# Weight chunks on ScalarE's queue, and output tiles between v tiles, in a four-layer encoder on eight cores

**Trace summary.** How to read it: one execution, slowest core, us unless ns; L and a number is a source line. 1 busy time by engine, 2 the same in 40 slices (tenths; PEclk the granted TensorE clock), 3 DMA queues, 4 the chain that set the end, 5 groups by cost and what they waited for, 6 DMA issues and landing times.

```text
span 3918.3 us, 80778 instructions; the slowest of 8 cores (3874.6 to 3918.3 us)
## 1 busy us (share of the span) xinstructions
PE 3698.3 (94%) x26574; PEld 2127.7 (54%) x26574; DVE 2366.9 (60%) x3835; ACT 1539.8 (39%) x3536; POOL 976.1 (25%) x1032
## 2 busy tenths in 40 slices
PE   6799999969999999999977999999999899999997
PEld 2455555635555555555534555555555455555554
DVE  4567666635667776666654644445555556676765
ACT  4344444423444444444344222222223234434342
POOL 0333333224444444444321111211000001111111
PEclk8899999989999999999988999999999999999998
DMA  8788888898877777878786555554333644444444
GB/s 258 153 201 201 193 200 192 202 256 198 182 176 170 171 167 175 188 176 189 173 188 186 137 123 132 137 145 127 102 100 96 183 165 136 135 158 128 160 136 167
DMA packets 440904, 652.35 MB, mean 166 GB/s; under 512 B 50992, under 2 KB 379056, under 8 KB 437936
## 3 DMA queue, kind: packets, MB, share of 16 engines
q1 hardware_dynamic: 373680, 586.34, 52.0%
q0 software_dynamic: 66816, 60.85, 13.1%
HBM read 609.63 MB, written 159.00 MB: 196 GB/s over the span
## 4 chain that ended last, share of the span: by engine, by line
PE 77%; DMA 10%; DVE 4%; issue 3%; SPq 2%; POOL 2%; ACT 2%; DVEq 0%; ACTq 0%; POOLq 0%
PE ps L393 45%; PE ps L407 18%; PE ps L528 6%; PE ps L482 5%; DMA asc<-uni 2%; DMA xw<-xr 2%; DMA xn<-xT 2%; DMA xr<-xw 2%; DMA uni<-stconv 1%; PE ps L375 1%; SPq L1635 1%; DVE big L1010 1%; PE ps L422 1%; PE ps L569 1%; POOL accl L1321 1%
## 5 line engine op out<-in xcount | busy, mean ns | idle before, releaser
L393 PE MATMUL ps<-h,win 128*128 128x384 bf16 x12672 | 2173.5, 328 | 58.7 <-DVE h L937 23.2
L393 PEld LDWEIGHTS ps<-h,win 128*128 128x128 bf16 x12672 | 1227.0, 98 | 911.1 <-issue 140.4
L1332 POOL TENSOR_TENSOR accn<-accn,sq 128x384 f32<-128x384 f32 x308 | 307.7, 999 | 2149.7 <-ACT sq L639 1281.3
L407 PE MATMUL ps<-ymA,wr 128*128 128x384 bf16 x4224 | 723.9, 327 | 6.9 <-DMA wr<-wq 6.9
L407 PEld LDWEIGHTS ps<-ymA,wr 128*128 128x128 bf16 x4224 | 410.2, 98 | 299.1 <-issue 33.9
L1363 POOL TENSOR_TENSOR uni<-par 128x1024 bf16<-128x1024 f32 x176 | 353.0, 2008 | 514.2 <-PE ps L482 514.2
L1010 DVE TENSOR_TENSOR_SCAN big<-big 128x399 f32<-128x399 f32 (+1 forms) x264 | 312.3, 1183 | 158.4 <-ACT hp L696 139.7
L639 ACT ACTIVATE sq<-xr 128x384 f32<-128x384 f32 x231 | 120.4, 522 | 605.3 <-DVE xr L953 597.3
L482 PE MATMUL ps<-uni 128*32 128x384 bf16 (+1 forms) x5632 | 276.7, 338 | 52.6 <-DMA uni<-asc 40.3
L953 DVE TENSOR_TENSOR xr<-ps,xr 128x384 f32<-128x384 f32 x264 | 146.2, 554 | 290.4 <-PE ps L407 201.1
L1058 DVE TENSOR_TENSOR accl<-accl,big 128x384 f32<-128x384 f32 x154 | 206.2, 1339 | 143.6 <-ACT big L739 135.8
(11 more groups left out here) (136 smaller groups left out, 3076.7 us busy)
## 6 DMA issues: line engine op xcount, KB each, us to landing
wr<-wq SPq DMA_DIRECT2D x376, 512.0 KB, 5.4
uni<-asc SPq DMA_DIRECT2D x640, 97.8 KB, 3.9
wq<-wst POOLq DMA_DIRECT2D x464, 128.0 KB, 7.1
xw<-xr SPq DMA_DIRECT2D x264, 192.0 KB, 5.6
xn<-xw SPq DMA_DIRECT2D x264, 192.0 KB, 4.2
xr<-xw SPq DMA_DIRECT2D x264, 192.0 KB, 4.5
xn<-xT SPq DMA_DIRECT2D x160, 192.0 KB, 5.3
win<-wq SPq DMA_DIRECT2D x60, 512.0 KB, 8.7
```

Of the source, the lines that this page charges most:

```text
L393: inst = e.matmul(bank(key, T), lhsT=win[:, sl, k * 256 + (ct % 2) * 128:k * 256 + (ct % 2) * 128 + 128], rhs=h[:, n % 2, k, :], start=(k ...
L407: inst = e.matmul(bank(key, T), lhsT=wr[:, s, k * 128:(k + 1) * 128], rhs=ym[:, k, :], start=(k == 0), stop=(k == 15))
L1332: e.tensor_tensor(out=accn[:, :], in0=accn[:, :], in1=sq[:, q % 2, :], op=ALU.add).then_inc(gps_sb.sem, gps_sb.add(("fsqd", q)))
```

**Timings so far.**

- times of 3 runs, us: 3913.44, 3917.82, 4530.26 (median 3917.82)
- profiled execution, us: 3919.88, span of its slowest core 3918.3
- spans of the other cores, us: 3874.6 to 3914.6
- busy share: TensorE 94%, VectorE 60%, ScalarE 39%, GpSimd 25%
- moved by DMA: 652 MB, 166 GB/s
- chain of waits: TensorE 77%, DMA 10%, VectorE 4%, issue 3%
- mean granted TensorE clock: 0.978 to 0.983

**Reference program.**

```python
def rmsnorm(x, g):
    xf = x.astype(jnp.float32)
    y = xf * lax.rsqrt(jnp.mean(xf * xf, axis=-1, keepdims=True) + RMS_EPS)
    return (y * g.astype(jnp.float32)).astype(x.dtype)
...
    for i in range(DEPTH):
        kind, j = i % N_MIXERS, i // N_MIXERS
        h = rmsnorm(x, norm_g[i])
        if kind == 0:
            p = h @ pool_in_w[j]                                   # (B,T,2E)
            u, z = p[..., :D_INNER], p[..., D_INNER:]
            y, st = pool_mixer(u, pool_hist[j], offset, pool_w[j], pool_scale[j])
            out = (y * jax.nn.silu(z)) @ pool_out_w[j]
...
        elif kind == 1:
            p = h @ conv_in_w[j]                                   # (B,T,3E)
            a, gl, z = p[..., :D_INNER], p[..., D_INNER:2 * D_INNER], p[..., 2 * D_INNER:]
            y, st = conv_mixer(a * jax.nn.sigmoid(gl), conv_hist[j], conv_w[j], conv_b[j],
                               conv_norm_g[j], conv_norm_b[j])
            out = (y * jax.nn.silu(z)) @ conv_out_w[j]
...
        else:
            p = h @ sgu_in_w[j]                                    # (B,T,3E)
            u, v, z = p[..., :D_INNER], p[..., D_INNER:2 * D_INNER], p[..., 2 * D_INNER:]
            y, st = sgu_mixer(u, v, sgu_w[j], sgu_b[j], sgu_norm_g[j], sgu_norm_b[j])
            out = (y * jax.nn.silu(z)) @ sgu_out_w[j]
...
        x = x + out
    return rmsnorm(x, final_g), ...
```

```python
    vn = layernorm(v, ng, nb)
    ...
    s = jnp.einsum('hij,bnjhc->bnihc', wm, vc) + jnp.transpose(bs[:, :L])[:, :, None]
    y = u * s.reshape(B, T, E)
```

**Change tried.** The functions `wait_stage`, `ring_loads`, `chunk_of`, `win_loads` and `step` move from SyncE's program to ScalarE's, where `step` is called after the work of each step. In the first group of a new layer, one more of the layer's chunks is allowed with each step; before, two more a step in the conv layer and all in the later ones. The first three row tiles of group 1 are asked for at step 0 of group 0, ahead of raw weights, not at step 4. In the gating layer, from its second group on, the eight v tiles of the second and third row block alternate with the eight output tiles as `V_OUT` says. VectorE's and ScalarE's programs follow that order.

```diff
+V_OUT = ((1, 0, (0,)), (1, 1, ()), (1, 2, (1,)), (1, 3, (2, 3)),
+         (2, 0, (4,)), (2, 1, (5,)), (2, 2, (6,)), (2, 3, (7,)))
...
         def gating(n):
...
+                vrows(n, 1, 1)
+                row_sum(n - 2)
+                out(n - 1, 0, 2, n)
+                out(n - 1, 1, 3, n)
+                vrows(n, 2, 4)
+                for m in range(2, 8):
+                    out(n - 1, m, 3 + m, n)
+                    if m == 4:
+                        shift(n)
             else:
                 vrows(n, 0, 0)
-            vrows(n, 1, 1)
-            row_sum(n - 2)
-            out(n - 1, 0, 2, n)
-            out(n - 1, 1, 3, n)
-            vrows(n, 2, 4)
-            for m in range(2, 8):
-                out(n - 1, m, 3 + m, n)
...
+                row_sum(n - 2)
+                for c, q, ms in V_OUT:
+                    vtile(n, c, q, 1 if c == 1 else 4)
+                    for m in ms:
+                        out(n - 1, m, 2 + m + (m > 1), n)
...
     def scalar(e):
         w = Waiter(e)
+        state = {"ring": 8, "win": set()}
+
+        def wait_stage(c):
+            i = STAGE_AT[c]
+            w.wait_ge(d_stage[i % 8], i)
+
+        def ring_loads(n, pos):
+
+            while state["ring"] < len(ring):
+                i = state["ring"]
+                if i >= NWR and ring_pos[i - NWR] >= (n, pos):
+                    break
+                w.wait_ge(mm_tile, ring[i - NWR][1])
+                wait_stage(ring[i][0])
+                e.dma_start(out=wr[:, i % NWR, :], in_=wq[ring[i][0]]).then_inc(
+                    d_wr[i % NWR].sem, d_wr[i % NWR].add(i, 16))
+                state["ring"] += 1
...
+        def win_loads(n, pos):
...
+            order = list(range(24)) if nl < 3 else list(range(8, 20))
+
+            order = order[:(8, 16, 6)[nl - 1] + (0 if g == GL else max(pos, 0))]
+            for sl in order:
...
+        def step(n, pos):
+            ring_loads(n, pos)
+            win_loads(n, pos)
...
+                if n or ct == 15:
+                    step(n, ct + 1)
...
+                step(n, st + 1)
             for i in range(5):
...
                 row_sq(n - 1, i)
+                step(n, 17 + i)
...
             vrows(n, 0)
-            vrows(n, 1)
+            step(n, 1)
+            if n == 2 * NG:
+                vrows(n, 1)
             row_rs(n - 2)
-            row_sq(n - 1, 0)
-            row_sq(n - 1, 1)
-            vrows(n, 2)
+            for m in (0, 1):
+                row_sq(n - 1, m)
+                step(n, m + 3)
+            vrows(n, 2 if n == 2 * NG else 1)
             for m in range(2, 8):
+                if m == 7 and n > 2 * NG:
+                    vrows(n, 2)
                 row_sq(n - 1, m)
+                step(n, m + 4)
...
+                step(n, 12 + ct)
...
     def vector(e):
...
             vstats(n, 0)
-            vstats(n, 1)
-            out(n - 1, 0)
-            out(n - 1, 1)
-            vstats(n, 2)
...
+            else:
+                for c, q, ms in V_OUT:
+                    vstat(n, c, q)
+                    if q == 3:
+                        vaggr(n, c)
+                    for m in ms:
+                        out(n - 1, m)
...
     def sync(e):
...
         def win_loads(n, pos):
...
-            if g == GL:
-                order = order[:(8, 16, 6)[nl - 1]]
-            elif nl == 1:
-                order = order[:10 + 2 * pos]
...
         def first_rows(s):
 
-            for j in {4: (0, 1, 2), 5: (3, 4), 6: (5, 6), 7: (7, 8), 8: (9, 10), 12: (11,), 13: (12, 13), 14: (14, 15)}.get(s, ()):
+            for j in {5: (3, 4), 6: (5, 6), 7: (7, 8), 8: (9, 10), 12: (11,), 13: (12, 13), 14: (14, 15)}.get(s, ()):
                 xn_load(1, j)
...
                 if n == 0:
+                    if s == 0:
+                        for j in range(3):
+                            xn_load(1, j)
                     for i in {0: (9, 10, 11, 12), 2: (13,), 4: (14, 15, 16), 5: (17,), 6: (18,), 8: (19,)}.get(s, ()):
                         first_load(i)
-                if n or s >= 14:
-                    step(n, s)
```

More of the change, by code:

```diff
@@ L518, in conv, with vtile, shift @@
             ln_sum(n)
+        def vtile(n, c, q, pos):
+            key = (n, "v", 4 * c + q)
+            take(key)
+            for sl in (2 * q, 2 * q + 1):
+                w.wait_ge(d_win[sl], (2, sl))
+            for k in range(8):
+                w.wait_ge(vec_sb, (n, "h", k))
+                inst = e.matmul(bank(key, 512), lhsT=h[:, n % 2, k, 128 * c:128 * c + 128],
+                                rhs=win[:, 2 * q:2 * q + 2, k * 256:(k + 1) * 256], start=(k == 0), stop=(k == 7))
+            inst.then_inc(mm_tile.sem, mm_tile.add(key))
+            for sl in (2 * q, 2 * q + 1):
+                win_used[2, sl] = (key, (n, pos))
         def vrows(n, c, pos):
             for q in range(4):
[L522 to L532, removed]
+                vtile(n, c, q, pos)
+        def shift(n):
+            key = (n, "b", 0)
+            take(key)
+            w.wait_ge(vec_sb, "wm")
+            for hd in range(4):
+                inst = e.matmul(bank(key, 128, hd * 128), lhsT=ones_e[:, :], rhs=wm[:, hd, :],
+                                start=True, stop=True)
+            inst.then_inc(mm_tile.sem, mm_tile.add(key))
         def gating(n):
@@ L583, in scalar, with chunk_of @@
         w = Waiter(e)
+        state = {"ring": 8, "win": set()}
[12 more added lines that the diff above has]
+                state["ring"] += 1
+        def chunk_of(l, sl):
+            if l == 1:
+                return C_CONV + sl
+            if l == 2:
+                return C_SGU + sl
+            if sl < 12:
+                return C_L3 + C_WG + sl - 8
+            return C_L3 + C_Z + sl - 12
+        def win_loads(n, pos):
+            l, g = divmod(n, NG)
+            if g == 0 and l:
+                nl = l
+            elif g == GL and l < 3:
+                nl = l + 1
+            else:
+                return
+            order = list(range(24)) if nl < 3 else list(range(8, 20))
+            order = order[:(8, 16, 6)[nl - 1] + (0 if g == GL else max(pos, 0))]
+            for sl in order:
+                if (nl, sl) in state["win"]:
+                    continue
+                used = win_used.get((nl - 1, sl))
+                if used is not None:
+                    if used[1] >= (n, pos):
+                        continue
+                    w.wait_ge(mm_tile, used[0])
+                if nl == 1 and sl in (8, 9):
+                    if n < NG:
+                        continue
+                    w.wait_ge(d_uo, ("uo", 0))
+                if nl == 1 and sl in (10, 11):
+                    w.wait_ge(mm_tile, (0, "H", 3))
+                if nl == 1 and sl == 20:
+                    if n < NG:
+                        continue
+                    w.wait_ge(act_ps, (GL, "u", 15))
+                wait_stage(chunk_of(nl, sl))
+                e.dma_start(out=win[:, sl, :], in_=wq[chunk_of(nl, sl)]).then_inc(
+                    d_win[sl].sem, d_win[sl].add((nl, sl), 16))
+                state["win"].add((nl, sl))
+        def step(n, pos):
+            ring_loads(n, pos)
+            win_loads(n, pos)
         def convert(i):
@@ L868, in gating @@
                     row_sq(n - 2, m)
+                    step(n, m - 7)
                 ln_mean(n - 1)
@@ L905, in scalar @@
             row_sq(NS - 1, m)
+            ring_loads(NS, 2 * m + 2)
         row_rs(NS - 1)
@@ L1161, in conv, with vstat, vaggr @@
                     hrow(n + 1, 7)
+        def vstat(n, c, q):
+            if n > 2 * NG and q == 0:
+                w.wait_ge(act_sb, (n - 1, "vnb", c))
+            key = (n, "v", 4 * c + q)
+            w.wait_ge(mm_tile, key)
+            if c == 0 and q == 0:
+                w.wait_ge(vec_sb, "bst")
+            elif q == 0:
+                w.wait_ge(vec_sb, (n, "vvar", c - 1))
+            e.bn_stats(out=bst[:, q * 6:(q + 1) * 6], in_=bank(key, 512)).then_inc(
+                vec_sb.sem, vec_sb.add((n, "vst", c)))
         def vstats(n, c):
-            if n > 2 * NG:
-                w.wait_ge(act_sb, (n - 1, "vnb", c))
             for q in range(4):
[L1167 to L1174, removed]
+                vstat(n, c, q)
+            vaggr(n, c)
+        def vaggr(n, c):
             w.wait_ge(vec_sb, (n, "vst", c))
@@ L1181, in states @@
         def states(n, c, q):
-            w.wait_ge(d_tab[0], q)
+            w.wait_ge(d_tab[0], 3)
             w.wait_ge(act_ps, (n, "v", 4 * c + 3))
@@ L1206, in gating @@
             vstats(n, 0)
-            vstats(n, 1)
-            out(n - 1, 0)
-            out(n - 1, 1)
-            vstats(n, 2)
             if g == 0:
+                vstats(n, 1)
+                out(n - 1, 0)
+                out(n - 1, 1)
+                vstats(n, 2)
                 w.wait_ge(d_sgu, "all")
@@ L1217, in gating @@
                         vec_sb.sem, vec_sb.add("wm"))
```

(23 more changed lines are left out.)

**Forecast.** TensorE was taken to set the end (77% of the chain, 94% busy), with about 220 us idle to be had. Terms 8 + 15 + 15 + 4 + 9 - 4 + 3 = 50 us less gave 3868 us, range 3830 to 3908.

**Outcome.** About level: a run takes 0.38% more time than it did.

After the change the kernel takes 3942.33 us (median of 16 runs), before it 3926.41 us (16 runs). The ratio, after to before, is 1.0038 with a 95% interval of 1.0024 to 1.0053: some 15 us slower, clear of the noise and well inside 2%. All ratios leave out executions in which one half of the chip ran at a lower clock; the medians given are of all executions. The profiled execution took 3935.97 us, with spans of 3894.1 to 3934.4 us over the cores.

The account below looks back on a forecast made before the run.

Parts of the forecast that it names:

- with the chunks on their own queue, small transfers no longer stand behind them: At pooling to conv and conv to gating, small transfers were to stop queuing behind 512 KB weight chunks: 15 us off each.
- the third boundary: At 3023 to 3200 us, with 16 us of TensorE idle time, the chunks' own queue was to save 4 us.
- Fewer a step: Fewer weight chunks a step on ScalarE's queue, claimed with the queue move to free small transfers; no size of its own.
- The start, 8 us: First 210 us: the 11.54 us wait for group 2's rows goes, raw chunks come later, 15.59 us wait stays; net 8 us.
- Output tiles between v tiles, 9 us gained, 4 us lost: Gating: 9 us gained from TensorE's 11.9 us behind residual adds; late last v tile costs 0.5 us a group, 4 in all.
- Higher clock after shorter gaps, 3 us: TensorE's clock was to rise as its idle gaps shortened, saving 3 us.
- The rival that was named: In-order ScalarE blocks before an eviction TensorE needs, 1 us in 44 groups, plus longer gating coupling: 3960 us; no separate chance.

**Why the prediction was wrong.**

The forecast was 3868 us, 50 us less; the kernel became some 15 us slower. It failed in how transfers on two queues meet, and in the waits that a request takes with it into another engine's program.

**The main cause.** The weight chunks, on ScalarE's queue, are no longer ordered with SyncE's transfers, and they were asked for at two bad moments. In the first pooling layer a 512 KB chunk went out just ahead of rows that the next group's norm waits for; TensorE then waited for GpSimd's sum, 67.28 us a group instead of 65.15, 16.6 us in eight groups. With only the moment moved by one tile, on the same queue, a group took 64.98 us. In the first gating group the input chunks, one for each 2.6 us output tile, stood ahead of ring chunks, whose median landing was 20.4 us; the in-projection began at 90.9 us of the group instead of 77.0, and the group took 14.3 us longer. With those chunks held back it began at 77.0 again. With all chunks back on SyncE's queue, and the rest of the change kept, the kernel stood at 1.0000 of before (0.9984 to 1.0017). With both moments mended on ScalarE's queue it was faster than before, at 0.9963 (0.9935 to 0.9991).

**The step "with the chunks on their own queue, small transfers no longer stand behind them", 15 us at each large boundary.** This failed. From pooling to conv the group took 123.4 us before and 123.0 after. Chunks landed sooner (10.3 to 8.1 us), small transfers later (98 KB loads of the conv branch 5.0 to 6.0 us, rows 5.9 to 8.2), with the DMA engines 94% busy before and 95% after. The long pieces of the chain were read as a place in a queue. They were a share of bandwidth, and a wait inside the program: two chunks may only come when the store of the pooled states has landed. SyncE stood for that before, ahead of the conv branch's first store. After the change ScalarE stood for it, 10.5 us in the mean of the cores, with copies out of PSUM behind it, and the store took 11.1 us to land instead of 5.6. So TensorE waited less for the conv branch's loads (32.5 to 23.3 us), but 4.2 us for ScalarE, where it had not waited before, and the second store of the conv branch went out at 22.6 us of the group instead of 18.0. The Trainium skill, "DMA: Bandwidth & Descriptors", section "Queues, rings and completion order", has each DMA engine take turns among the queues it has work for. By that rule a second queue of large chunks gets more turns beside the small transfers, not fewer; the trace agrees in direction, with both pairs of landing times. From conv to gating the last conv group went from 169.6 to 165.3 us, but with all chunks back on SyncE's queue it took 162.6, so that gain is not the queue's, and the first gating group lost 14.3. At the third boundary, forecast at 4 us, the last two gating groups went from 153.5 to 150.8 us, and they took 150.8 with the chunks back as well.

**Small transfers delayed elsewhere.** The forecast had no term for steady pooling, as it ran at 98% busy (544.67 of 554 us). Work without slack has no gain to give, but it can lose, and it held the larger loss. In that stretch a wait of TensorE for the norm's sum, 6.6 us in six waits, was already in the profile before: a chain with no slack.

**"Fewer a step" as an unmixed good.** This failed too. A step of the program is not a unit of time: 2.6 us per output tile in gating, some 4 us in pooling.

**The start, 8 us.** Mis-sized. Group 0 went from 88.2 to 87.1 us, and 85.8 to 87.0 us in the experiments, so the early rows are worth 1 to 2 us; the chain still held 8.09 us for them (11.54 before). The rest of the start's gain, 4.4 us in group 1, came from the ring's queue: with the pooling ring back on SyncE the group took 87.1 us again, and with all chunks back 86.9.

**Output tiles between v tiles, 9 us gained, 4 us lost.** The direction of both held, and both were mis-sized. The 11.9 us behind residual adds were those of the slowest core; the mean of the eight is 4.2 us, with none on three of them. After the change no core waits there. In their place TensorE waits for the copy out of the last v tile: 5.0 us in gating groups 2 to 4 and 4.1 us in groups 5 to 9, in the mean of the cores. Groups 2 to 4 went from 89.1 to 88.4 us each, 2 us in all, and groups 5 to 9 from 86.93 to 87.35 us each, 2 us the other way.

**Higher clock after shorter gaps, 3 us.** Nothing of it shows: the granted clock was 0.980 before and 0.980 after, in the mean of the cores.

**The rival that was named,** ScalarE blocked in its order ahead of a copy that TensorE needs, at 1 us in each of 44 groups, did not come about in that form: steady groups of the second pooling layer, with as many issues, kept their length (639.0 us for the last ten before, 639.4 after). It did come about once, at the boundary from pooling to conv, for the 10.5 us above.

**What to carry to other kernels.**

One queue is also an order: a chunk behind the rows that are wanted first is a priority that costs nothing, and a second queue gives it up. Before moving large transfers to a queue of their own, read the DMA share of the stretch. Where it is high, the question for each one is which small transfer, in steady stretches too, it will now run beside. A second queue can still pay when the moments are right: the kernel with both moments mended took 0.9963 of before. A request takes its waits with it, so look at what stands behind it in the new engine's program: here 10.5 us of ScalarE. And a wait read on the slowest core is not yet a wait of the kernel: 11.9 us there were 4.2 in the mean. Spread prefetches by time and by what else must land then, not by program steps.

**What the runs showed of the hardware.**

With the pooling ring on SyncE's queue and the gating chunks held back to the in-projection, four of eight cores kept a granted clock of 0.81 for about 90 us of gapless work (930 to 1020 us on core 7) after the pooling to conv boundary, and lost 16 to 20 us there; in the kernel before, all eight took 110.8 to 110.9 us for that group. So differences of a few us in one profiled execution, behind a boundary, are not to be read as the kernel's.

An issue on ScalarE took about 0.33 to 0.4 us, and it was hidden in steady groups: with eight a group in ScalarE's program, and asked for one tile later, a pooling group took 64.98 us against 65.15 before. A request of ScalarE's shows in the trace ahead of squares that stand before it in the program (350.37 us, while the square of row 0 starts at 350.56): it does not wait until they have run, so a chunk goes out earlier than its line suggests. A wait of the request's own does hold what follows: ScalarE stood 11.22 us for the store of the pooled states before its next copy out.
